# U rows, V rows and searches of a product-key expert layer: another order of the first tiles' work on one core

## The chip, the cores and the metric
One core of a Trainium2 chip runs the whole program. The metric is the device time of one execution in microseconds. Engines are named as in the profile: PE is TensorE (PEld its weight loads), DVE is VectorE, ACT is ScalarE, POOL is GpSimd, SP is SyncE, which here only issues loads and stores.

## The reference
One layer: a mixer (gated linear attention beside an mLSTM, four heads each, in chunks) and, on its result, PEER, a retrieval of experts by product keys. 1024 prompt tokens and 8 sample tokens, width 1024. The part the change touches is PEER:
```python
q = (xb @ wq).reshape(TOKEN_BLOCK, PEER_HEADS, 2, PEER_DQ // 2)
s = jnp.einsum('thcd,ckd->thck', q, subkeys)
sv, si = lax.top_k(s, PEER_TOPK)
cand = sv[:, :, 0, :, None] + sv[:, :, 1, None, :]
top_v, top_pos = lax.top_k(cand, PEER_TOPK)     # 16 of 256 pairs: eidx, one expert each
g = jax.nn.softmax(top_v)
u = u_tab[eidx]
a = jax.nn.gelu(jnp.einsum('td,thkd->thk', xb, u), approximate=False)
v = v_tab[eidx]
return jnp.einsum('thk,thkd->td', g * a, v)
```
Per token there are 8 heads x 16 experts = 128 rows of U and 128 rows of V, each of 1024 float32 numbers.

## The kernel before, in words
Tokens are cut into tiles of 128, tiles 0 to 7 for the prompt and a small tile 8 for the sample tokens. Two functions run first: one normalises and makes gates, one does the mixer for chunks 0 to 3 (C0 = 4). Then `merged` does everything else: for each prompt tile the output projection and norm ("out", "norm2"), the search (heads "q", "qT", "sc" on PE and ACT; "best", "sums", "pick" on DVE, which end in a list of indices), 128 U rows, gelu and weights, 128 V rows and the final norm; and between them the mixer for chunks 4 to 7.

A U row ("u", n, k) is one gather: POOL issues an indirect DMA (L1957) that brings, for each of the 128 tokens of tile n, the row of the U table of its k-th expert, 512 KB in all, into one of RU = 4 buffers; then DVE multiplies it with the tokens' normed rows and adds up (L2502), which frees the buffer. A V row ("v", n, k) is one gather for one token, 128 experts' rows, again 512 KB, into one of RV = 7 buffers; PE weighs and adds them up (L2127), four rows at a time, which frees four buffers. V rows of a tile need all its U rows (gelu), and U rows of a head need that head's search ("pick").

All engines walk one list, made by `merged_schedule` when the program is built; each engine takes from it its own instructions and does them strictly in the order of the list, with semaphores in between. So an item that waits on one engine holds up all that is later in the list on that engine. SP's loads and stores and POOL's gathers stand in the same list.

The list is made of slots. `rows_items` gives groups of 128 slots: group -1 (i = -1) holds U rows of tile 0 from row 21 on (the first 21 lie between the heads of tile 0's own search), group i holds the V rows of tile i, one a slot, and beside them U rows of tile i + 1, four rows ahead (V_LAG); those first four rows, `lead`, come at the end of the group before. Group 7 has V rows alone and the sample tokens' rows. The background work, that is searches and mixer, is laid over ranges of these slots by a planner: `spans` names for each chain of items a first and a last slot, counted from the start of group -1, and the items are spread evenly over the range by the table `COST`. Before, the ranges are: searches of tiles 1 to 3 in slots 64 to 200, the mixer in 200 to 448, tile 4's out, norm and search in 448 to 556; tiles 5 to 8 have one group each. The `pause` items have a cost and no instructions: they leave slots free while SP's loads come in. In a slot the background items come ahead of the rows.

Of the kernel before, what the change touches and what calls it, by code (L numbers as in the profile page):

```python
# [20 lines left out]
CHUNKS = T // P  # L21
# [12 lines left out]
SLOTS = PH * TOPK  # L34
# [458 lines left out]
C0 = 4  # L493
# [849 lines left out]
V_LAG = 4  # L1343
# [23 lines left out]
def begin_items(n):  # L1367

    order = [("tile_in", n, 0)] + [("search_in", n, 0)] if n in (0, C0) else [("tile_in", n, 0)]
    if n == C0:  # L1370
        order += [("pause", n, 0)]
    return order + [("out", n, k) for k in range(4)] + [("norm2", n, 0), ("x2_out", n, 0)]


def search_items(n, after_head, ending):

    order = [("hT", n, 0)]
    for t in range(PH + 3):
        if t >= 3:
            order += [("best", n, t - 3), ("sums", n, t - 3)]  # L1380
        if 2 <= t < PH + 2:
            order += [("sc", n, t - 2)]
        if 1 <= t < PH + 1:
            order += [("qT", n, t - 1)]
        if t < PH:
            order += [("q", n, t)]
        else:
            third = len(ending) * (t - PH) // 3
            order += ending[third:len(ending) * (t - PH + 1) // 3]
        if t >= 3:  # L1390
            order += [("pick", n, t - 3)] + after_head(t - 3)
    order += [("softmax", n, 0)]
    if n < CHUNKS:
        order += [("idxT", n, 0)]
    return order


def prepare_items(n, ending=()):
    return begin_items(n) + search_items(n, lambda hd: [], list(ending))
# [51 lines left out]
def rows_items():  # L1451

    slots = []
    for i in range(-1, CHUNKS):
        extra = {20: [("xr_in", i, 0)] if i >= 0 else []}
        if i >= 0:
            for part in range(2, 8):
                extra.setdefault(16 * part - 10, []).append(("fill", i, part))
        if 0 <= i < C0 - 2:
            extra[60] = [("h2_in", i + 2, 0)]  # L1460
        if i == CHUNKS - 1:
            extra[2] = [("spread", CHUNKS, 0), ("xr_in", CHUNKS, 0)]
            for h in range(PH):
                extra.setdefault(40 + 4 * h, []).append(("us", CHUNKS, h))
                extra.setdefault(84 + 4 * h, []).append(("vs", CHUNKS, h))
            extra[58] = [("gelu_s", CHUNKS, 0), ("weigh_s", CHUNKS, 0)]
            extra[74] = [("gelu_s", CHUNKS, 1), ("weigh_s", CHUNKS, 1)]
            extra.setdefault(120, []).append(("sum", CHUNKS, 0))
            extra.setdefault(121, []).append(("squares", CHUNKS, 0))
            extra.setdefault(124, []).extend([("final", CHUNKS, 0), ("store_y", CHUNKS, 0)])  # L1470
        for o in range(SLOTS):
            slot = list(extra.get(o, []))
            if i >= 0:
                slot.append(("v", i, o))
            k = o + V_LAG if i >= 0 else o + EARLY
            if i + 1 < CHUNKS and k < SLOTS:
                slot.append(("u", i + 1, k))
            slots.append(slot)
        lead = [[("u", i + 2, k)] for k in range(V_LAG)] if i + 2 < CHUNKS else [[]] * V_LAG
        n = i + 1  # L1480
        ends = []
        if n < CHUNKS:
            ends += [("gelu", n, 0)] + lead[0] + [("weigh", n, 0)] + lead[1] + [("wT", n, 0)]
        if i >= 0:
            ends += [("sum", i, 0), ("squares", i, 0)]
        ends += lead[2]
        if i >= 0:
            ends += [("final", i, 0), ("store_y", i, 0)]
        if n < CHUNKS:
            ends += [("fill", n, 0), ("fill", n, 1)] + lead[3]  # L1490
        slots[-1] += ends
    return slots


EARLY = 3 * (PH - 1)


def merged_schedule():

    def early_rows(hd):  # L1500
        return [("u", 0, 3 * hd + t) for t in range(3)] if hd < PH - 1 else []

    def with_rows_in(items, n):
        at = items.index(("x2_out", n, 0)) + 1
        return items[:at] + [("h2_in", n, 0)] + items[at:]

    order = with_rows_in(begin_items(0), 0) + search_items(0, early_rows, [])
    slots = rows_items()

    def chain(tiles):  # L1510
        items = begin_items(tiles[0]) if tiles else []
        for n in tiles:
            items += search_items(n, lambda hd: [], begin_items(n + 1) if n + 1 in tiles else [])
        return items

    spans = [(with_rows_in(chain(range(1, C0)), 1), SLOTS - 64, 2 * SLOTS - 56),
             (mixer_items(), 2 * SLOTS - 56, C0 * SLOTS - 64),
             (with_rows_in(prepare_items(C0), C0), C0 * SLOTS - 64, C0 * SLOTS + 44)]
    for n in range(C0 + 1, TILES):
        items = prepare_items(n)  # L1520
        lo = (n - 1) * SLOTS + (46 if n == C0 + 1 else 0)
        spans.append((with_rows_in(items, n) if n < CHUNKS else items, lo, (n - 1) * SLOTS + SLOTS - 10))
    work = [[] for _ in slots]
    for items, lo, hi in spans:
        cost = [COST.get(what, 0.0) for what, n, k in items]
        done_cost, total = 0.0, sum(cost)
        for item, c in zip(items, cost):
            work[lo + min(int((hi - lo) * done_cost / total), hi - lo - 1)].append(item)
            done_cost += c
    for background, slot in zip(work, slots):  # L1530
        order += background + slot
    for n in range(CHUNKS):
        for k in range(SLOTS):
            assert order.index(("u", n, k)) > order.index(("pick", n, k // TOPK))
    return order


def merged(nc, io, res):

    with ExitStack() as ctx:  # L1540
# [16 lines left out]
        def take(n):  # L1557
# [192 lines left out]

        ident = res["ident"]
        order = merged_schedule()
        u_turn = {(n, k): at for at, (what, n, k) in
                  enumerate([item for item in order if item[0] in ("u", "us")])}
# [879 lines left out]
```

How the kernel before makes its waits and increments, by code:

```python
    def __call__(self, ins):  # L56
        self.count += 1
        ins.then_inc(self.sem, 1)
        self.eng.wait_ge(self.sem, self.base + self.count)
        if self.mark is not None:
            self.eng.sem_inc(self.mark, 1)
# [136 lines left out]
        @block.gpsimd  # L198
        def _(pool):
            ident, mask = res["ident"], res["upper"]
            nc.gpsimd.memset(ident[:], 0.0).then_inc(ident_done, 1)
            nc.gpsimd.memset(rows[:], 0.0).then_inc(consts_done, 1)
            nc.gpsimd.memset(ones[:], 1.0).then_inc(consts_done, 1)
            nc.gpsimd.memset(mrun[:], 0.0).then_inc(consts_done, 1)
            nc.gpsimd.memset(res["eye8"][:], 0.0).then_inc(ident_done, 1)
            pool.wait_ge(ident_done, 2)
            pool.wait_ge(consts_done, 2)
            nc.gpsimd.affine_select(out=ident[:], in_=ident[:], compare_op=ALU.not_equal, fill=1.0,
                                    base=0, pattern=[[-1, P]], channel_multiplier=1).then_inc(ident_done, 1)
# [2 lines left out]
                                    base=0, pattern=[[1, P]], channel_multiplier=-1).then_inc(ident_done, 1)  # L212
            nc.gpsimd.affine_select(out=res["eye8"][:], in_=res["eye8"][:], compare_op=ALU.not_equal, fill=1.0,
                                    base=0, pattern=[[-1, NS], [1, NS]], channel_multiplier=0).then_inc(ident_done, 1)
            pool.wait_ge(hc_done, done(1))
            for g in range(NG):
                load_group(pool, io, res, g, 0)
# [1130 lines left out]
def after(eng, sem, count):  # L1350
    if count > 0:
        eng.wait_ge(sem, count)
```

## Time and profile before

| | |
|---|---|
| median of the runs | 4680.0 us (4673.32 to 4686.96, 3 runs) |
| the profiled execution | 4679.2 us, its span 4677.2 us |
| PE busy | 3341 us, 71% |
| DVE busy | 2699 us, 58% |
| POOL busy | 2279 us, 49% |
| ACT busy | 683 us, 15% |
| DMA | 1286 MB, mean 275 GB/s |

The shares are averages over stages with different limits. The merged function's first gather is at 1172 us; from there to the end lie the 2064 gathers. A position in the list is found in the trace by counting the gathers on POOL, the U reduces on DVE or the V matmuls on PE in the order of the list, since none of them is missing. Times in the rows are us from the start of the span; in a row of a timeline the first number is the start, the second the duration, and what stands in brackets is how long the engine was idle before it and what ended that.

### The profile page before, as it was taken

How to read it: one execution, taken by the hardware profiler on the slowest of the kernel's cores; microseconds unless marked ns; L12 is line 12 of the kernel's file. 1: busy time of each engine (PE TensorE's matmuls, PEld its weight loads, DVE VectorE, ACT ScalarE, POOL GpSimd, SP SyncE). 2: the span in 40 equal slices, each digit the busy share in tenths (PEclk: the TensorE clock that was granted, in tenths of full speed). 3: DMA queues.
4: the chain of work that ended last, by engine and by line, in shares of the span. 5: the costliest groups of instructions: out<-in, count | busy, mean ns of one | idle time of the engine just before them, and what ended most of it. 6: DMA issues, size and time to landing. Idle time of an engine off the chain costs nothing.

```text
span 4677.2 us, 37741 instructions
## 1 busy us (share of the span) xinstructions
PE 3341.1 (71%) x11487; PEld 1422.7 (30%) x11487; DVE 2699.0 (58%) x7500; ACT 683.1 (15%) x1389; POOL 2278.7 (49%) x2122
## 2 busy tenths in 40 slices
PE   5698989896405673988888956667576666676676
PEld 3354535354204441444344422222121121111111
DVE  4435344443869885566566644778666566656600
ACT  2122222121000000333333310000000000000000
POOL 0000000000363464566565646777677677777754
PEclk7799999897757886999899978888787788777799
DMA  4214141414485699899999989999999999999998
GB/s 156 59 39 131 40 129 41 128 41 155 157 270 193 242 348 298 321 377 320 348 317 372 329 284 401 381 383 372 342 402 377 349 397 384 376 378 375 365 329 288
DMA packets 454273, 1285.70 MB, mean 275 GB/s; under 512 B 77136, under 2 KB 160648, under 8 KB 452040
## 3 DMA queue, kind: packets, MB, share of 16 engines
q0 software_dynamic: 308768, 1129.45, 65.5%
q1 hardware_dynamic: 145320, 154.07, 10.2%
q8 instruction: 80, 1.31, 0.1%
q14 instruction: 105, 0.86, 0.1%
HBM read 1244.15 MB, written 39.20 MB: 274 GB/s over the span
## 4 chain that ended last, share of the span: by engine, by line
DMA 19%; PE 17%; POOL 15%; DVE 14%; issue 8%; SPq 3%; ACT 0%; DVEq 0%; POOLq 0%; ACTq 0%
DMA c_vb<-in_peer_v,c_idxT 13%; POOL c_ub L1957 8%; POOL c_vb L1957 8%; PE c_pj L2063 8%; PE c_acc L2127 5%; DMA c_ub<-in_peer_u,c_idx 5%; DVE c_ub L2502 4%; SPq L1871 1%; PE c_pj L1999 1%; SPq L1849 1%; DVE c_extra L2348 1%; DVE c_extra L2344 1%; DVE c_es L2350 0%; DVE c_si L2311 0%; PE c_pW L2024 0%
## 5 line engine op out<-in xcount | busy, mean ns | idle before, releaser
L2502 DVE CUSTOM_DVE_ANT_0 c_ub<-c_ub,c_h 128x1024 f32<-128x1024 f32 x1024 | 1241.6, 1224 | 829.9 <-DMA c_ub<-in_peer_u,c_idx 823.5
L2127 PE MATMUL c_acc<-c_vb,c_Z 128*32 128x512 f32 x4096 | 1189.1, 741 | 596.8 <-DMA c_vb<-in_peer_v,c_idxT 592.5
L1957 POOL DMA_INDIRECT c_ub<-in_peer_u,c_idx x1024 | 1118.6, 1092 | 721.7 <-DVE c_a L2502 404.0
L1957 POOL DMA_INDIRECT c_vb<-in_peer_v,c_idxT x1024 | 1103.0, 1077 | 576.7 <-PE c_acc L2127 313.6
L2127 PEld LDWEIGHTS c_acc<-c_vb,c_Z 128*32 128x32 f32 x4096 | 191.1, 121 | 1483.3 <-DMA c_vb<-in_peer_v,c_idxT 1153.1
L2063 PE MATMUL c_pj<-weights,c_extra 128*128 128x512 f32 (+1 forms) x1280 | 532.9, 571 | 53.9 <-DMA weights<-in_w_in 33.2
L827 PE MATMUL b_pj<-weights,b_hcB 128*128 128x512 f32 (+1 forms) x1280 | 521.6, 565 | 1.1 <-ACT b_s_v L1066 1.1
L482 POOL DMA_DIRECT2D weights<-in_w_in x40 | 36.5, 923 | 662.4 <-PE b_pj L827 648.2
L2063 PEld LDWEIGHTS c_pj<-weights,c_extra 128*128 128x128 f32 x1280 | 248.2, 198 | 327.1 <-issue 320.2
L827 PEld LDWEIGHTS b_pj<-weights,b_hcB 128*128 128x128 f32 x1280 | 246.3, 195 | 251.2 <-issue 244.1
L2024 PE MATMUL c_pW<-weights,c_extra 128*128 128x256 f32 (+1 forms) x720 | 196.6, 427 | 6.8 <-ACT c_extra L2165 6.8
L2040 PE MATMUL c_pZ<-c_subT,c_extra 128*128 128x128 f32 (+1 forms) x288 | 66.3, 369 | 142.7 <-DVE c_extra L2312 142.7
L1999 PE MATMUL c_pj<-weights,c_extra 128*128 128x512 f32 x256 | 130.5, 666 | 50.1 <-issue 36.6
L893 PE MATMUL b_pj<-weights,hTs 128*8 128x512 f32 (+1 forms) x320 | 142.9, 612 | 29.8 <-DVE b_s_gateA L1239 18.6
L2176 ACT ACTIVATE c_extra<-c_pY 128x256 f32<-128x256 f32 (+1 forms) x72 | 26.1, 362 | 914.3 <-PE c_pY L2033 914.3
L2024 PEld LDWEIGHTS c_pW<-weights,c_extra 128*128 128x128 f32 (+1 forms) x720 | 142.7, 207 | 45.8 <-issue 19.9
L2011 PE MATMUL c_pj<-ident,c_extra 128*128 128x128 f32 (+1 forms) x144 | 28.5, 376 | 135.7 <-DVE c_extra L2297 135.7
L2040 PEld LDWEIGHTS c_pZ<-c_subT,c_extra 128*128 128x128 f32 (+1 forms) x288 | 50.3, 238 | 201.1 <-issue 199.9
L2024 PE MATMUL c_pW<-c_extra 128*128 128x256 f32 (+1 forms) x432 | 105.0, 379 | 0.0
L679 POOL DMA_DIRECT2D weights<-in_w_out x1 | 0.9, 882 | 205.3 <-PE b_pj L827 205.3
L1999 PEld LDWEIGHTS c_pj<-weights,c_extra 128*128 128x128 f32 x256 | 53.8, 218 | 123.0 <-issue 123.0
L2502 DVE DVE_READ_ACCUMULATOR2_ANT c_a<- 128x1 f32 x1024 | 84.3, 82 | 0.0
(433 smaller groups left out, 3421.7 us busy)
## 6 DMA issues: line engine op xcount, KB each, us to landing
weights<-in_w_in POOLq DMA_DIRECT2D x32, 1024.0 KB, 8.1
weights<-in_w_in SPq DMA_DIRECT2D x32, 1024.0 KB, 22.9
c_ub<-in_peer_u,c_idx POOLq DMA_INDIRECT x1024, 6.3
c_vb<-in_peer_v,c_idxT POOLq DMA_INDIRECT x1024, 6.3
b_hcB<-hT_d SPq DMA_DIRECT2D x16, 512.0 KB, 5.3
b_s_C<-in_state_mlstm_c SPq DMA_DIRECT2D x8, 1024.0 KB, 12.7
out_s_c<-b_s_C SPq DMA_DIRECT2D x8, 1024.0 KB
c_extra<-hT_d SPq DMA_DIRECT2D x16, 512.0 KB, 7.3
```

What stands on the lines that cost most here:

```text
L827: last = nc.tensor.matmul(pj[g % 2][:, 0:WIDTH[g]], hc[:, b, k, :], w[g][:, k, :], start=(k == 0), stop=(k == KT - 1))
L893: last = nc.tensor.matmul(pj[g % 2][0:NS, 0:WIDTH[g]], res["hTs"][:, k, :], w[g][:, k, :], start=(k == 0), stop=(k == KT - 1))
L1849: sp.dma_start(taps[:, a_, k, 0:CONV], io["conv_w"][:, lo:lo + P].rearrange("j p -> p j"))\
L1871: sp.dma_start(w[group][:, :, at:at + width], io["w_in"].rearrange("(k p) n -> p k n", p=P) [:, :, first + h * width:first + (h + 1) * wid ...
L1957: nc.gpsimd.indirect_dma_start(out=out, out_offset=None, in_=io[table], in_offset=bass.IndirectOffsetOnAxis(ap=at, axis=0)).then_inc(loade ...
L1999: last = nc.tensor.matmul(pj[half][0:rows, :], src, wout[:, kt, half * 512:(half + 1) * 512], start=(kt == 0), stop=(kt == KT - 1))
L2024: last = nc.tensor.matmul(pW[0:rows, 0:2 * DK], hT[:, kt, 0:rows], from_wq[:, k * 2 * DK:(k + 1) * 2 * DK], start=(kt == 0), stop=(kt == K ...
L2040: last = nc.tensor.matmul(pZ[0:rows, c * NK:(c + 1) * NK], qT[:, c, 0:rows], subT[:, c, :], start=True, stop=True)
L2063: last = nc.tensor.matmul(pj[g_ % 2][:, 0:WIDTH[g_]], hc[:, b, kt, :], w[g_][:, kt, :], start=(kt == 0), stop=(kt == KT - 1))
L2127: last = nc.tensor.matmul(acc[half][j * SUB:(j + 1) * SUB, :], Z[:, lo:lo + SUB], vb[:, turn % RV, half * 512:(half + 1) * 512], start=(s ...
L2344: last = nc.vector.tensor_tensor(hot[0:rows, c], bc(pi[0:rows, c, :], 2, TOPK), bc(iota[0:rows, :], 1, TOPK), ALU.is_equal)
L2502: nc.vector.tensor_tensor_reduce(ub[:, turn % RU, :], ub[:, turn % RU, :], h2[:, b, :], 1.0, 0.0, ALU.mult, ALU.add, a[:, b, k:k + 1]).the ...
```

## The change
It alters three things of the list, and nothing of any instruction.
1. The searches of tiles 1 to 3 go from slots 64 to 200 to slots 120 to 236: tile 0's U rows in group -1 (rows 21 to 127, slots 0 to 106) have none of their items beside them.
2. In group 0 the U rows of tile 1 start at slot 24 instead of four rows ahead (LATE = 24), and their 128 rows are spread over the 104 slots that are left, two in one slot of some; the four lead rows at the end of group -1 are gone. Group 0 still ends with tile 2's lead rows.
3. The mixer goes from slots 200 to 448 to slots 236 to 468, tile 4's search from 448 to 556 to 468 to 556. All later ranges stay.

```diff
@@ -1472,11 +1472,15 @@
             slot = list(extra.get(o, []))
             if i >= 0:
                 slot.append(("v", i, o))
+            if i == 0:
+                slot += [("u", 1, k) for k in range(SLOTS) if LATE + k * (SLOTS - LATE) // SLOTS == o]
+                slots.append(slot)
+                continue
             k = o + V_LAG if i >= 0 else o + EARLY
             if i + 1 < CHUNKS and k < SLOTS:
                 slot.append(("u", i + 1, k))
             slots.append(slot)
-        lead = [[("u", i + 2, k)] for k in range(V_LAG)] if i + 2 < CHUNKS else [[]] * V_LAG
+        lead = [[("u", i + 2, k)] for k in range(V_LAG)] if 0 <= i < CHUNKS - 2 else [[]] * V_LAG
         n = i + 1
@@ -1493,6 +1497,7 @@
 EARLY = 3 * (PH - 1)
+LATE = 24
@@ -1513,9 +1518,9 @@
-    spans = [(with_rows_in(chain(range(1, C0)), 1), SLOTS - 64, 2 * SLOTS - 56),
-             (mixer_items(), 2 * SLOTS - 56, C0 * SLOTS - 64),
-             (with_rows_in(prepare_items(C0), C0), C0 * SLOTS - 64, C0 * SLOTS + 44)]
+    spans = [(with_rows_in(chain(range(1, C0)), 1), SLOTS - 8, 2 * SLOTS - 20),
+             (mixer_items(), 2 * SLOTS - 20, C0 * SLOTS - 44),
+             (with_rows_in(prepare_items(C0), C0), C0 * SLOTS - 44, C0 * SLOTS + 44)]
```

## Rows read from the trace of the kernel before
**Rows 1.** Busy time by stretch of the span; columns as in its first line.
```profile
core 0: us, PE busy (x) PEld busy (x) DVE busy (x) ACT busy (x) POOL busy (x), PEclk, DMA share, GB/s
1273.00:1379.00 106.00, 5.25 (x13) 2.03 (x11) 69.08 (x113) 0.00 (x0) 68.56 (x56) 0.55 0.83 276
1379.00:1512.00 133.00, 63.84 (x231) 49.09 (x232) 116.07 (x351) 7.23 (x18) 59.21 (x47) 0.72 0.63 204
1512.00:1558.00 46.00, 25.34 (x113) 19.60 (x111) 31.11 (x122) 5.68 (x12) 0.99 (x3) 0.83 0.24 90
1558.00:1787.00 229.00, 148.38 (x622) 82.10 (x622) 202.76 (x644) 12.92 (x35) 155.87 (x144) 0.79 0.92 334
...
1890.00:2741.00 851.00, 736.73 (x2806) 359.25 (x2805) 542.83 (x1452) 318.03 (x541) 519.99 (x458) 0.93 0.94 335
2741.00:3095.00 354.00, 212.74 (x697) 69.47 (x698) 213.25 (x560) 15.02 (x41) 224.80 (x218) 0.77 0.98 371
```
**Rows 2.** Waits, 1273 to 1379 us: us in total, times, longest us.
```profile
POOL c_ub L1957 <- DVE c_a L2502: 28.9, 30, 1.6
DVE c_ub L2502 <- DMA c_ub<-in_peer_u,c_idx: 37.8, 47, 1.7
```
**Rows 3.** Timeline of POOL, the gather behind tile 0's first V row.
```profile
1557.97 1.88 POOL L1957 DMA_INDIRECT c_ub<-in_peer_u,c_idx  x1 [44.71 <-DVE c_a L2502]
```
**Rows 4.** Timeline of DVE, the reduce of tile 0's U row 84.
```profile
1382.72 1.23 DVE L2502 CUSTOM_DVE_ANT_0 c_ub<-c_ub,c_h 128x1024 f32<-128x1024 f32 x1 [0.63 <-DMA c_ub<-in_peer_u,c_idx]
```
**Rows 5.** Timeline of DVE, two U reduces back to back.
```profile
1402.11 1.22 DVE L2502 CUSTOM_DVE_ANT_0 c_ub<-c_ub,c_h 128x1024 f32<-128x1024 f32 x1
1403.26 1.22 DVE L2502 CUSTOM_DVE_ANT_0 c_ub<-c_ub,c_h 128x1024 f32<-128x1024 f32 x1
```
**Rows 6.** Timeline of DVE: tile 1's norm, heads' first maxima, tile 3's index copy.
```profile
1394.57 1.28 DVE L2291 TENSOR_TENSOR c_extra<-c_extra,c_pj 128x512 f32<-128x512 f32 x2
...
1399.77 1.28 DVE L2297 SCALAR_TENSOR_TENSOR c_extra<-c_extra,c_stat 128x1024 f32<-128x1024 f32 x1
...
1416.64 0.49 DVE L2308 MAX8 c_sv<-c_pZ 128x8 f32<-128x128 f32 x2
...
1542.10 0.50 DVE L2308 MAX8 c_sv<-c_pZ 128x8 f32<-128x128 f32 x2 [12.74 <-PE c_pZ L2040]
...
1550.74 0.49 DVE L2308 MAX8 c_sv<-c_pZ 128x8 f32<-128x128 f32 x2
...
1795.93 0.28 DVE L2496 CAST c_idxT<-c_pY 128x128 uint32<-128x128 f32 x1
```
**Rows 7.** Waits of DVE, 1558 to 1787 us, then 1379 to 1787 us.
```profile
DVE c_ub L2502 <- DMA c_ub<-in_peer_u,c_idx: 17.9, 13, 3.1
DVE c_sv L2308 <- PE c_pZ L2040: 1.8, 1, 1.8
...
DVE c_ub L2502 <- DMA c_ub<-in_peer_u,c_idx: 31.2, 23, 5.3
DVE c_sv L2308 <- PE c_pZ L2040: 14.5, 2, 12.7
```
**Rows 8.** Mixer: PE's and POOL's waits, the first weights' wait, a V group on PE.
```profile
PE c_pW L2111 <- DVE c_extra L2457: 60.6, 15, 5.6
...
PE c_acc L2127 <- DMA c_vb<-in_peer_v,c_idxT: 2.9, 3, 1.4
...
POOL c_vb L1957 <- PE c_acc L2127: 134.2, 40, 20.7
...
PE c_pj L2063 <- DMA weights<-in_w_in: 33.2, 1, 33.2
...
1883.17 1.92 PE L2127 MATMUL c_acc<-c_vb,c_Z 128*32 128x512 f32 x16
```
**Rows 9.** PE's wait for V rows, 2700 to 2966 us; tile 6's V rows.
```profile
PE c_acc L2127 <- DMA c_vb<-in_peer_v,c_idxT: 79.7, 37, 14.0
...
4066.00:4422.00 356.00, 242.31 (x739) 52.90 (x737) 230.13 (x570) 9.74 (x33) 274.82 (x252) 0.77 0.99 376
```

## The prediction
> **What bounds the kernel now.** I read the table by stretch first, because the share of busy time over the whole span mixes stages with different limits [rows 1]. Positions are written (group, slot): group -1 is the 128 slots of tile 0's U rows, group i the 128 slots of tile i's V rows. The stretch borders were found by counting the gathers in program order: 1379 us is (-1, 64), 1558 us the first steady slots of group 0, 1787 us (0, 72), 2741 us (2, 64), 3095 us (3, 44). The reader is to see four limits in turn.
> In 1273 to 1379 us U rows run alone: 56 gathers in 106 us, 1.89 us a row, with DVE at 65% and the DMA engines at 83%. The limit is the ring of four U buffers: POOL waits for a reduce to free a buffer before it may issue the next gather, and DVE waits for that gather [rows 2].
> From 1379 us the searches of tiles 1 to 3 join in, and DVE sets the pace: it is busy 116 of 133 us, 31 of 46 us and 203 of 229 us. The weak spot is 1512 to 1558 us, with the DMA engines at 24%: tile 0's V rows wait in POOL's queue behind a tile 1 U gather, which sits 44.7 us for a buffer, because DVE has a backlog of search ahead of the reduce [rows 1, 3].
> From 1890 to 2741 us (the mixer for chunks 4 to 7) the DMA share is 0.94, which looks like a full machine. The waits say otherwise: PE is busy 737 of 851 us, waits 2.9 us for V rows and 60.6 us for the mixer's own chain on DVE, while POOL waits 134 us for PE to free V buffers [rows 1, 8]. PE, with the mixer's chain, is the limit there.
> From 2741 us on the DMA engines are full (0.98), and PE waits 79.7 us for V rows [rows 1, 9]; tile 6's V rows with tile 7's U rows take 356 us for 256 rows at 0.99, 1.39 us a row [rows 9].
>
> **The change part by part.** Nothing is added or taken away as work: the same 2064 gathers, searches and mixer steps are put in another order. All before (-1, 64) is the same, so the sum begins at 1379 us.
> **Tile 0's U rows alone.** 43 rows are left. At 1.89 us each they take 81.4 us. The last row ahead of them has its reduce at 1382.7 us [rows 4]; the last reduce then ends near 1382.7 + 81.4 + 1.2 = 1465.3 us. Before, search work lay between these reduces. In exchange DVE stands idle for 81.4 less 43 reduces at the back-to-back distance of 1.15 us [rows 5], 32 us.
> **Start of the search.** It now sits in slots 120 on, behind these reduces. Tile 1's norm takes 6.5 us (1394.57 to 1401.05) and from there to its first search maximum 15.6 us pass, transpose, query and scores on PE [rows 6]: first maximum at 1487.4 us. The gelu of tile 0 and the first fills lie beside this on ACT; they may cost 3 us, and I leave that to the range. V gathers no longer stand behind a tile 1 U row, so seven V rows are loaded by then.
> **Slots (0, 0) to (0, 23), V and search.** By the planner's costs 32 of the chain's 116 slots are 101 of its 366 units; less 18.9 for the tile's begin, 2.4 for hT and 13.2 to fill the pipeline, at 12.4 units a head, that is 5.4 heads. A head takes DVE 8.64 us when nothing is beside it (1542.10 to 1550.74) [rows 6]: 46.7 us, to 1534 us. The 24 V rows hide under that, as a V group of four rows costs PE 1.92 us [rows 8]. If PE's order made each head wait for a V group as well, it would be some 60 us.
> **Slots (0, 24) to (0, 107), V, U and search.** 104 U rows of tile 1 fall in these 84 slots (two in one slot out of about four). DVE has 18.6 heads x 8.64 = 160.7 us, two norms 13.0 us and 104 reduces x 1.15 = 119.6 us: 293 us. The 188 rows need 188 x 1.39 = 261 us of DMA, so DVE is the limit. How much it will idle the trace doesn't show; the nearest row is 1558 to 1787 us, where it waited 17.9 + 1.8 us in 229 us [rows 7]. Scaled to the longer stretch that is 28 us; the ends are 0 and 58 us (3.1 us, the longest wait of that row, once for each head). So 321 us, and the search ends at 1855 us. Before, it ended at 1796 us [rows 6]. Shift: **+59 us**, with 36 more slots and 64 more gathers done (36 V, 28 U).
> **The mixer's stretch, 232 slots in place of 248.** The wait of PE for the first weights, 33.2 us [rows 8], stays: SP issues those loads behind the end of the searches in both. 16 V rows fewer lie between the steps. As PE limits, they are worth 16 x 1.92 / 4 = 7.7 us. If DMA limited, the 24 rows fewer (16 V, 8 U) would be worth 24 x 1.39 = 33 us, and nothing at the other end. I take **-8 us**, from PE's waits.
> **Tile 4's search, 88 slots in place of 108.** 40 rows fewer, and DMA is full: 40 x 1.39 = **-56 us** (-45 us if the reload of the output weights, for which the planner's pause shrinks from 21 to 17 slots, is late). At (3, 44) both orders are at the same point, and what follows is the same.
> **Waits that move.** Queued behind the V gathers on POOL are U gathers and the other way round, and PE's V groups stand in order behind the scores of the search, which wait for DVE. That loop exists before too; in the new dense slots it has 1.24 U rows a slot instead of one. Tile 2's and 3's rows of h2, which SP loads at (0, 60) and (1, 60), are stored about (0, 35) and (0, 74), ahead of that.
> **Sum.** +59 - 8 - 56 = -5 us against the profiled execution's 4679.2 us (its span is 4677.2 us; the median of the runs is 4680.0 us, 0.8 us above): some **4675 us**. The gain in group -1 is nearly all given back, since the rows that were moved forward were taken for the larger part from a stretch where PE limits and they cost little.
>
> **The rivals.**
> One: DVE runs the dense slots almost without gaps. For it: in 1558 to 1787 us its waits are 13 in number and 3.1 us at most [rows 7], and a denser supply of U rows gives it more to do. Idle 8 us in place of 28: 4655 us.
> Two: the mixer's stretch shrinks by its DMA. For it: DMA share 0.94 [rows 1]; against it: PE's 2.9 us of waiting for V rows [rows 8]. -33 us in place of -8: 4650 us.
> Three, slower: PE, DVE and POOL go in lockstep in (0, 24) to (0, 107): POOL's V gather waits for PE, PE's V group stands behind a head's scores, these wait for DVE, and DVE waits for a U gather that is queued behind that V gather. Place: once in each of 18.6 heads; price 3.1 us [rows 7], 58 us in place of 28: +30, 4705 us. It decides from some 47 us of idle time, 2.5 us a head.
> Four: U rows and search did well together before, and taking them apart wastes DVE. DVE waited 31.2 + 14.5 us between 1379 and 1787 us [rows 7]. If as much remained beside the work of now (43 + 104 reduces 169 us, 24 heads 207 us, three norms 19 us), and the 32 us of idle in the U rows and the 15.6 us of the start came on top, the search would end at 1379 + 395 + 46 + 48 = 1868 us, 13 us later than I have it: 4688 us. Beside this stands a rule of the Trainium skill, Perfetto Trace Analysis, section Optimization Strategy: where the limiting engine changes over time, interleaving those regimes may help. The change takes one such pair apart (a ring-limited stretch and a DVE-limited one) and makes another (V rows and search), so by the rule alone it goes either way; the trace agrees with it as far as DVE, 65% busy with U rows alone, is 87% with both [rows 1].
> That the change doesn't do what it says, V rows of tile 0 not beginning earlier, would need tile 0's gelu to be late; nothing on ACT is in its way for long.
>
> **How the numbers follow.** Forecast 0.38 (4675, its own range 4662 to 4692), one 0.17 (4655), two 0.14 (4650), three 0.17 (4705), four 0.14 (4688). About 0.3%, 14 us, is what a measurement of this kernel can tell from no change: 4666 to 4694 is "the same". Faster: most of one and two and a tail of the forecast, 0.33. Slower: three, and a tail of four, 0.22. Same: 0.45. For 8 in 10 the range runs from 4638 us (rivals one and two in part together, idle near its lower end) to 4712 us (idle at its upper end with a slower start).
>
> **What the profile of after would show.** 43 U gathers 1.89 us apart to some 1460 us, and no POOL wait of tens of microseconds at the first V rows; the first search maximum of tile 1 near 1487 us; the search's last index copy near 1855 us; a mixer stretch as long as before within 10 us, with PE's waits for V rows still near nothing; (3, 44) near 3090 us; later tiles at 1.39 us a row. Wrong if the index copy comes before 1835 or after 1880 us, or if the mixer's stretch is shorter by 25 us or more, which would make DMA its limit.

## The result and the profile after

| | before | after |
|---|---|---|
| median of the runs (lowest to highest) | 4678.2 us (4658.5 to 4695.0) | 4698.5 us (4686.9 to 4708.0) |
| the profiled execution, its span | 4679.2, 4677.2 us | 4688.1, 4686.1 us |

The ratio is 1.0039, with an interval of 1.0024 to 1.0054: the changed kernel is slower by some 18 us, where 5 us faster was forecast. The changed kernel run a second time (e11 below) gave 1.0039 [1.0017, 1.0062].

Line numbers behind the diff are 5 higher in the changed kernel (L2111 is L2116, L2127 is L2132). The last point that both orders reach by the same code is the reduce of tile 0's U row 84: 1382.7 us before, 1380.4 us after. From there on, by the starts of the same instructions in both traces:

| from, to | before | after | difference | the same in e11 | forecast |
|---|---|---|---|---|---|
| U row 84, tile 3's index copy (end of the searches) | 413.2 | 468.5 | +55 | +55.6 | +59 |
| index copy, last of the mixer's 16 steps | 958.5 | 964.5 | +6 | -0.5 | -8 |
| last mixer step, gather (3, 64) | 397.0 | 347.1 | -50 | -44.1 | -56 |
| gather (3, 64), last V group | 1515.8 | 1515.7 | 0 | +2.0 | 0 |
| sum | | | **+11** | **+13** | -5 |

Both sums lie in what the interval of the ratio allows (11 to 25 us), at its lower end. Of the mixer's term and tile 4's only the sum is firm: -44 in both profiles, where -64 was forecast. How it splits between the two moves by 6 us from one profile of the same kernel to the other, so single differences of that size in the mixer mean little below.

The table by stretch (columns as in its first line) answers to [rows 1]:
```profile
core 0: us, PE busy (x) PEld busy (x) DVE busy (x) ACT busy (x) POOL busy (x), PEclk, DMA share, GB/s
1273.00:1376.70 103.70, 4.34 (x11) 1.60 (x9) 68.42 (x111) 0.00 (x0) 69.88 (x56) 0.53 0.84 278
1376.70:1459.00 82.30, 0.00 (x0) 0.00 (x0) 53.52 (x88) 0.00 (x0) 49.55 (x44) 0.50 0.82 274
1487.00:1534.00 47.00, 41.42 (x246) 27.40 (x246) 44.48 (x193) 4.75 (x14) 24.07 (x25) 0.98 0.74 257
1534.00:1849.00 315.00, 197.61 (x823) 111.47 (x824) 286.43 (x898) 17.63 (x46) 203.46 (x184) 0.79 0.90 320
1912.00:2813.00 901.00, 768.89 (x2848) 375.10 (x2848) 537.63 (x1467) 326.41 (x555) 496.08 (x444) 0.91 0.91 318
2813.00:3110.00 297.00, 175.45 (x608) 60.15 (x612) 183.74 (x497) 12.77 (x33) 188.48 (x175) 0.74 0.97 367
4073.00:4430.00 357.00, 242.15 (x746) 53.05 (x741) 230.90 (x572) 10.05 (x34) 274.31 (x252) 0.79 0.99 376
```
The mixer and tile 4's search of before, cut at the same two instructions:
```profile
1858.00:2754.00 896.00, 774.18 (x2912) 375.91 (x2911) 551.72 (x1487) 325.82 (x556) 533.05 (x471) 0.92 0.94 335
2754.00:3097.00 343.00, 208.27 (x682) 65.18 (x682) 208.33 (x535) 12.94 (x34) 221.87 (x214) 0.77 0.99 376
```
Row by row: 44 U gathers now run alone at the pace of before (1.87 us each, PE without an instruction). The dense slots keep DVE 91% busy. The mixer has 27 gathers fewer beside it (444 for 471) and yet takes 5 us more (901 for 896; in e11 895, which is as long as before), with less on the DMA engines (0.91 for 0.94). Tile 4's stretch has 39 gathers fewer and is 46 us shorter. Tile 6 is as before.

Timeline of POOL after (start, duration, idle time before and what ended it): the last U gather that runs alone, the first and seventh V gather of tile 0, and the eighth.
```profile
1456.77 1.77 POOL L1962 DMA_INDIRECT c_ub<-in_peer_u,c_idx  x1 [0.84 <-DVE c_a L2507]
1458.85 0.97 POOL L1962 DMA_INDIRECT c_vb<-in_peer_v,c_idxT  x1 [0.30 <-issue]
...
1466.34 0.94 POOL L1962 DMA_INDIRECT c_vb<-in_peer_v,c_idxT  x1 [0.31 <-issue]
1493.37 1.13 POOL L1962 DMA_INDIRECT c_vb<-in_peer_v,c_idxT  x1 [26.09 <-PE c_acc L2132]
```
The 44.71 us of [rows 3] are gone; POOL waits 26.1 us for PE instead, with seven V rows loaded. Timeline of DVE after: tile 0's weights, tile 1's first maximum, tile 3's index copy.
```profile
1482.48 0.29 DVE L2512 TENSOR_TENSOR c_weight<-c_ga,c_g 128x128 f32<-128x128 f32 x1 [12.17 <-ACT c_ga L2247]
1487.10 0.50 DVE L2313 MAX8 c_sv<-c_pZ 128x8 f32<-128x128 f32 x2 [4.33 <-PE c_pZ L2045]
...
1848.86 0.28 DVE L2501 CAST c_idxT<-c_pY 128x128 uint32<-128x128 f32 x1
```
Waits of the mixer after, 1912 to 2813 us (total, times, longest), which answer to [rows 8], and below them two rows of before (1858 to 2754 us):
```profile
POOL c_vb L1962 <- PE c_acc L2132: 231.8, 48, 34.9
...
PE c_pW L2116 <- DVE c_extra L2462: 63.5, 15, 6.1
...
PE c_pj L2068 <- DMA weights<-in_w_in: 34.6, 1, 34.6
PE c_pj L2068 <- issue: 28.6, 4, 9.8
...
DVE c_extra L2424 <- DMA c_extra<-in_ml_norm_g: 20.9, 2, 10.5
```
```profile
DVE c_extra L2419 <- DMA c_extra<-in_ml_norm_g: 17.7, 3, 9.7
...
PE c_pj L2063 <- issue: 15.4, 4, 7.9
```
The mixer's chain and the first weights are as before. What is new stands before the projections c_pj, which read the weights: 28.6 us for 15.4, put down to "issue", that is to nothing that the profile shows. These waits stand where a new head's weights are due. In some of these steps (3 and 7 after, 3, 7 and 11 before) DVE waits for the next head's norm gains, two loads of 128 KB, the second `in_ml_norm_g`, which SP issues behind the weights.

**The mixer step by step.** The 16 steps (4 heads x 4 chunks) are cut at the add that ends each (DVE, L2457, after L2462), step 0 at the first projection. Head h's 9.4 MB of weights (10 DMAs) are issued in steps 4h - 2 and 4h - 1 and are first used in step 4h - 1, by the projection for step 4h. T1 and T2 mark the steps in which the V rows of tile 0 and of tile 1 end.

| step | 0 | 1 | 2 | 3 | 6 | 7 | 9 | 10 | 11 | other seven | sum |
|---|---|---|---|---|---|---|---|---|---|---|---|
| before | 88.2 | 52.8 | 60.9 T1 | 51.3 | 51.7 | 73.1 | 51.8 | 52.8 | 63.4 T2 | 351.2 | 896.9 |
| after | 96.8 T1 | 51.4 | 51.9 | 63.1 | 49.5 | 66.5 | 59.0 T2 | 50.8 | 65.1 | 347.0 | 901.1 |

The 16 slots fewer do show: a plain step falls from some 52 to 51 us. Against it stand step 0 (+9, it now holds tile 0's end), step 3 (+12) and step 9 (+7, tile 1's end), less step 2 (-9) and step 7 (-7). Step 3 in the trace after: PE's wait in it, SP's issues of the weights ahead of it, and the DMA engines in 40 slices of 1.6 us from 2112 to 2176 us.
```profile
2141.79 1.03 PE L2095 MATMUL c_pZ<-c_extra 128*128 128x257 f32 x4
2152.15 6.18 PE L2068 MATMUL c_pj<-weights,c_extra 128*128 128x512 f32 x8 [9.33 <-issue]
```
```profile
2071.31 17.46 SPq L1876 DMA_DIRECT2D weights<-in_w_in  x5
...
2093.63 42.94 SPq L1876 DMA_DIRECT2D weights<-in_w_in  x5
```
```profile
DMA  9999999999999999999999999996000699999999
GB/s 394 395 399 387 397 394 385 391 396 395 394 396 396 390 382 357 388 397 390 402 390 392 397 394 375 374 361 172 14 0 0 148 307 358 307 330 361 415 397 417
```
The DMA engines run at some 390 GB/s until 2155 us; PE stands from 2143 to 2152 us, frees no V buffer, and so the engines fall to nothing just behind it: both lose. In the kernel before the second five loads of the same head were out in 26 us, and the same projection started with no wait in brackets:
```profile
2034.45 25.93 SPq L1871 DMA_DIRECT2D weights<-in_w_in  x5
```
```profile
2091.94 7.13 PE L2063 MATMUL c_pj<-weights,c_extra 128*128 128x512 f32 x16
```
The last load that this projection reads landed 39.6 us into step 3 after, just ahead of the projection's start (39.7 us); before, it landed 16.9 us into the step and was read at 32.6 us.

### The profile page after: what moved, and what is told of

It reads as the page before. It is cut to its first block, busy times and chain, and to the rows that moved or that the text cites. A ratio compares the mean times of both kernels' runs of the same rounds, so it can differ in the third digit from the quotient of the medians.

```text
span 4686.1 us, 37733 instructions
## 1 busy us (share of the span) xinstructions
PE 3298.9 (70%) x11487; PEld 1411.2 (30%) x11487; DVE 2696.4 (58%) x7500; ACT 683.8 (15%) x1389; POOL 2278.8 (49%) x2122
## 4 chain that ended last, share of the span: by engine, by line
DMA 18%; PE 18%; DVE 16%; POOL 15%; issue 8%; SPq 1%; ACT 1%; DVEq 0%; POOLq 0%; ACTq 0%
DMA c_vb<-in_peer_v,c_idxT 11%; PE c_pj L2068 8%; POOL c_ub L1962 8%; POOL c_vb L1962 7%; DMA c_ub<-in_peer_u,c_idx 6%; PE c_acc L2132 5%; DVE c_ub L2507 5%; SPq L1854 1%; PE c_pj L2004 1%; DVE c_extra L2353 1%; DVE c_extra L2349 1%; PE c_pW L2029 1%; DVE c_es L2355 1%; DVE c_si L2316 1%; DVE c_si L2324 1%
## 5 line engine op out<-in xcount | busy, mean ns | idle before, releaser
L2132 PE MATMUL c_acc<-c_vb,c_Z 128*32 128x512 f32 x4096 | 1158.1, 737 | 574.1 <-DMA c_vb<-in_peer_v,c_idxT 569.8
L2132 PEld LDWEIGHTS c_acc<-c_vb,c_Z 128*32 128x32 f32 x4096 | 187.6, 120 | 1430.0 <-DMA c_vb<-in_peer_v,c_idxT 1099.3
L2045 PE MATMUL c_pZ<-c_subT,c_extra 128*128 128x128 f32 (+1 forms) x288 | 65.1, 363 | 132.4 <-DVE c_extra L2317 132.4
L2181 ACT ACTIVATE c_extra<-c_pY 128x256 f32<-128x256 f32 (+1 forms) x72 | 26.1, 362 | 867.2 <-PE c_pY L2038 867.2
L2004 PEld LDWEIGHTS c_pj<-weights,c_extra 128*128 128x128 f32 x256 | 53.2, 216 | 122.7 <-issue 122.7
L2016 PEld LDWEIGHTS c_pj<-ident,c_extra 128*128 128x128 f32 (+1 forms) x144 | 24.3, 262 | 207.0 <-DVE c_extra L2302 202.2
```

The lines of the kernel that those rows point to most:

```text
L2004: last = nc.tensor.matmul(pj[half][0:rows, :], src, wout[:, kt, half * 512:(half + 1) * 512], start=(kt == 0), stop=(kt == KT - 1))
L2016: last = nc.tensor.matmul(pj[kt // 4][:, (kt % 4) * P:(kt % 4) * P + rows], h2p[0:rows, kt * P:(kt + 1) * P], ident[0:rows, 0:rows], start ...
L2045: last = nc.tensor.matmul(pZ[0:rows, c * NK:(c + 1) * NK], qT[:, c, 0:rows], subT[:, c, :], start=True, stop=True)
L2132: last = nc.tensor.matmul(acc[half][j * SUB:(j + 1) * SUB, :], Z[:, lo:lo + SUB], vb[:, turn % RV, half * 512:(half + 1) * 512], start=(s ...
```

## The experiments

**What a slot of the mixer costs (e1, e2, e3).** The forecast priced it by PE, at 7.7 us for 16 slots (0.48 us each), the second rival by DMA. e1 takes 20 more slots from the changed kernel's mixer, e2 gives it 20 more in front, e3 gives the kernel before 20 more behind.
```diff
# e1, on the changed kernel
-             (mixer_items(), 2 * SLOTS - 20, C0 * SLOTS - 44),
+             (mixer_items(), 2 * SLOTS - 20, C0 * SLOTS - 64),
# e2, on the changed kernel (searches now in slots 120 to 216)
-             (mixer_items(), 2 * SLOTS - 20, C0 * SLOTS - 44),
+             (mixer_items(), 2 * SLOTS - 40, C0 * SLOTS - 44),
# e3, on the kernel before
-             (mixer_items(), 2 * SLOTS - 56, C0 * SLOTS - 64),
+             (mixer_items(), 2 * SLOTS - 56, C0 * SLOTS - 44),
```


> The changed kernel, but the mixer's range ends at slot 448 as before the change, not 468: 212 slots in place of 232, tile 4's search gets its 108 slots back; searches and U rows of tile 1 stay as changed. Theory (PE with the mixer's chain limits the mixer's stretch, so rows in it are nearly free): 20 V and 20 U rows leave that stretch, which gets shorter by 20 x 0.48 = 10 us only, and go to a stretch where the DMA engines are full, 40 x 1.2 to 1.4 = 47 to 56 us: about 40 us slower than the changed kernel, 1.012 of the kernel before; the mixer's stretch from the searches' end to the last mix stays within 12 us of the changed kernel's 964 us. Rival (the DMA engines limit the mixer's stretch): what leaves one stretch costs the same in the other, no difference, 1.004 of the kernel before.

> The changed kernel, but the searches of tiles 1 to 3 are packed into slots 120 to 216 in place of 236, and the mixer gets 216 to 468, 252 slots in place of 232. Theory (DVE limits the searches, PE the mixer): some 25 U rows of tile 1 leave the searches' stretch, 25 x 1.15 = 29 us off DVE there, and cost the mixer's stretch 20 V rows x 0.48 = 10 us on PE: 19 us faster than the changed kernel, 1.000 of the kernel before; the searches end near 1820 us. Rival (DMA limits the mixer's stretch): 45 rows x 1.39 = 62 us are added there and 29 us taken off: 33 us slower than the changed kernel, 1.011.

> The kernel before, with one part of the change alone: the mixer's range ends at slot 468 and not 448 (268 slots in place of 248), tile 4's search has 88 slots. Searches, U rows and the mixer's first slot as before. Theory (PE limits the mixer): 20 V rows more in it cost 10 us, 40 rows fewer behind it save 47 to 56 us: 40 us faster than before, ratio 0.991, unless the DMA engines, at 0.94 there, fill up first: then 20 us of it are left, 0.996. Rival (DMA limits): no difference, 1.000.

| | slots | mixer us | step 3 | step 7 | step 11 | ratio to before |
|---|---|---|---|---|---|---|
| e1 | 212 | 867.6 | 55.0 | 58.7 | 50.1 | 1.0051 [1.0030, 1.0072] |
| after | 232 | 901.1 | 63.1 | 66.5 | 65.1 | 1.0039 [1.0024, 1.0054] |
| e2 | 252 | 937.1 | 65.3 | 62.6 | 63.2 | 1.0046 [1.0028, 1.0064] |
| before | 248 | 896.9 | 51.3 | 73.1 | 63.4 T2 | 1 |
| e3 | 268 | 935.4 | 67.2 | 68.5 | 68.3 | 0.9998 [0.9979, 1.0017] |

A slot is worth 1.7 to 1.9 us in all three, far above 0.48, and near what it gives back in tile 4's stretch (46 us for 20 slots, 2.3 us). So borders moved there change little: e1 was expected nearer 1.012 by the theory and e3 near 0.991; both came as the rival had them (1.004 and 1.000). e2 came between its theory (1.000) and its rival (1.011). In e1 31 of the 33.5 us that the mixer gets shorter lie in steps 3, 7 and 11, where weights are due; in e3 the three together are 16 of 38.5 us longer, and the rest is spread over other steps. PE's waits ahead of c_pj go the same way: e1 (1926 to 2794 us), then e3 (1869 to 2804 us).
```profile
PE c_pj L2068 <- issue: 4.8, 1, 4.8
```
```profile
PE c_pj L2063 <- issue: 39.5, 4, 14.9
```
**The weights themselves (e5, e6).** Heads 1 to 3 load an eighth of their weights, so what these kernels compute for them is not the reference's result: e5 in the changed kernel, e6 in the one before.
```diff
+                ks = slice(0, KT if h == 0 else 1)
-                    sp.dma_start(w[group][:, :, at:at + width],
+                    sp.dma_start(w[group][:, ks, at:at + width],
```


> The changed kernel, with the mixer's weights for heads 1 to 3 loaded for one of their eight row blocks only (1.2 MB in place of 9.4 MB at each change of head; the other blocks keep head 0's numbers, so what the mixer of chunks 4 to 7 computes for these heads is not the reference's). Theory (at a change of head the weights' load shares the DMA engines with the rows, and the step waits for it; elsewhere in the mixer PE limits): the steps before a change, 63.1, 66.5 and 65.1 us in the changed kernel, fall to some 52 us like their neighbours, the mixer from first projection to last mix from 901 to 865 us, ratio 0.996. Rival (these steps wait for the state, whose store must be done before the next head's state is loaded into the same place): they stay above 60 us, the mixer loses under 12 us, ratio 1.002.

> The kernel before with the same small weights for heads 1 to 3 (same part of the computation changed). Theory: of its steps 3, 7 and 11 (51.3, 73.1 and 63.4 us, the last with the end of tile 1's V rows in it) the second falls to 52 and the third to 60 us; the mixer from 897 to 873 us, ratio 0.995. The kernel before would then gain less from small weights than the changed one (24 against 36 us), because its tile ends lie in the steps in which the weights come in and give them time. Rival (state, not weights): under 12 us, and the same in both.

e5 gave 0.9926 [0.9904, 0.9948] of the kernel before, e6 0.9931 [0.9902, 0.9960]: with small loads **no difference between the two orders is left**, though these intervals alone leave room for some 17 us either way. Their profiles are closer: from U row 84 to the end e5 is 4 us longer than e6, where the full loads gave 11 and 13. The mixer takes 863 us in e5 and 875 in e6 (865 and 873 by the theory), so the loads cost 38 us in the changed order (32 by e11) and 22 in the old one. Steps 3, 7 and 11 are 52.2, 53.0 and 53.2 us in e5, PE's wait for weights before c_pj and DVE's for the gains are gone, and the same ten loads go out in 30 us in place of 60:
```profile
2073.12 9.72 SPq L1877 DMA_DIRECT2D weights<-in_w_in  x5
2088.91 20.05 SPq L1877 DMA_DIRECT2D weights<-in_w_in  x5
```
With them this small, the changed order's mixer is 12 us shorter than the old one's (863 for 875); from the searches' end on, as the forecast counts, it is 5 us shorter (930 for 935), near the forecast -8.

**The dense slots (e4).** `LATE = 24` becomes `LATE = 8`, which thins the second half of group 0 (1.07 U rows a slot).

> The changed kernel with tile 1's U rows let in 8 slots behind tile 0's V rows and not 24 (1.07 U rows a slot in place of 1.24). Theory (DVE limits the searches' stretch and has the same work whatever the order): searches end within 5 us of the changed kernel's 1849 us, ratio as the changed kernel's, 1.004. Rival (the dense U rows make DVE, PE and POOL wait for each other): with fewer rows a slot DVE's waits for U rows, 18.5 us in the changed kernel, fall by half, and it is some 10 us faster, 1.002. Other rival (V rows alone beside the search were an advantage): slower by 10 us, 1.006.

From U row 84 the searches end after 479 us, 10 us later than in the changed kernel: twice the 5 us that the theory allowed, and what the last rival says. That rival's ratio, 1.006, did not come: 1.0028 [1.0009, 1.0048] shows no difference from the changed kernel. The density of these slots is no loss: DVE's wait for U rows does not fall with fewer rows a slot, 19.5 us in e4 against 18.5 after. The row of after, 1534 to 1849 us:
```profile
DVE c_ub L2507 <- DMA c_ub<-in_peer_u,c_idx: 18.5, 11, 3.5
```
**The start of the mixer (e7, e8).** SP loads the convolution's taps behind the first head's weights in place of ahead of them: e7 in the changed kernel, e8 in the one before.
```diff
-    order += [("w_in", 0, g) for g in range(NG)] + [("gates_in", x, 0) for x in range(2)] + [("state_in", 0, 0), ("tail_in", 0, 0)]
+    order += [("w_in", 0, g) for g in range(NG)] + [("gates_in", x, 0) for x in range(2)] + [("state_in", 0, 0), ("tail_in", 0, 0), ("taps_in", 0, 0)]
```


> The changed kernel, with the 18 loads of the convolution's taps (elements of 4 bytes, 48 us on SP) issued behind the mixer's first weights, gates and states and not ahead of them. Theory (PE's wait for the first weights, 34.6 us, is SP's issue of the taps): the first projection comes 25 to 32 us sooner after the searches' end (63.5 us in the changed kernel, some 35 us here), and the whole, since PE limits what follows, by as much, ratio 0.998. Rival (the time comes back in the first step, which needs the taps, or the weights' load slows the rows by as much): within 8 us of the changed kernel, 1.002 or more.

> The kernel before with the taps' loads behind the first weights in the same way. Theory: 25 to 30 us faster than before, ratio 0.994. Rival as for the changed kernel: within 8 us of the kernel before, 0.998 or more.

The rival was right: in e7 the first projection comes 17 us earlier after the searches (46.6 us for 63.5), and step 0 is 19 us longer (115.8 for 96.8). e7 is 1.0035 [1.0016, 1.0054], e8 0.9992 [0.9970, 1.0015]. Timeline of PE in e7, the first projection and the wait in step 0 that took most of the gain back:
```profile
1905.12 8.65 PE L2072 MATMUL c_pj<-weights,c_extra 128*128 128x512 f32 x16 [15.83 <-DMA weights<-in_w_in]
...
1987.18 5.15 PE L2072 MATMUL c_pj<-weights,c_extra 128*128 128x512 f32 x8 [16.48 <-ACT c_extra L2212]
```
In the changed kernel that last wait is 4.97 us; step 0 of the kernel before has none there.

**Fewer rows where weights load (e9, e10).** The planner gets a cost for the loading steps, so that rows go elsewhere: e9 on the changed kernel (11 to 12 slots there), e10 on the one before. e11 is the changed kernel again.
```diff
+            pad = [("pad", m, g)] if x % C1 != C1 - 1 else []
-            return [("p", x, 2 * g), ("p", x, 2 * g + 1)] + more
+            return pad + [("p", x, 2 * g), ("p", x, 2 * g + 1)] + more
```


> The changed kernel, with the planner giving the mixer's steps in which the next head's weights are loaded 11 or 12 slots in place of 14, and the others 15. All work is done; only the spread of the rows over the mixer's steps differs. Theory (the weights' load and the rows compete for the DMA engines in those steps, PE limits the others at 0.48 us a slot): the steps ahead of a change of head fall from 63 to 66 us to some 56 us, the others rise by 0.5 us, the mixer gets 18 to 22 us shorter, ratio 0.999. Rival (the others, at 15 slots, become limited by DMA as in the kernel with 268 slots): they rise by 2 us each, 18 us in all, no gain, ratio 1.004.

> The kernel before with the same pads: 12 or 13 slots in steps with a load of weights, 16 in the others. Theory: only its step 7 and a part of step 11 waited for weights, 22 us in all, of which some 12 us go; the other steps reach the 16 slots at which the kernel with 268 slots took 54 us a step and not 52, 9 x 2.3 = 21 us: 9 us slower than before, ratio 1.002. Rival (steps with more slots cost PE's 0.48 us only): 8 us faster, 0.998.

A miss: steps 3, 7 and 11 fall by 2 to 3 us each in e9 (60.7, 63.1, 63.3) and others rise (step 9 to 66.8, with more rows at tile 1's end); mixer 908.7, ratio 1.0065 [1.0045, 1.0084]. PE's wait for the weights did fall, from 28.6 to 8.2 us, all of it in step 11; in steps 3 and 7 PE now waits 15.9 us ahead of the head's last projection for DVE, and DVE 14.2 and 12.0 us for the gains behind the weights. e10 is 1.0008 [0.9991, 1.0025], its mixer 903.6 us, with step 3 at 61.1 for 51.3. e11 repeats after within 2 us in nearly every step (mixer 895.3; steps 3 and 7: 61.9, 66.7). Yet what step 3 waits for is not the same: the projection that waited 9.33 us for weights after has no wait, and the head's last projection waits as long for the gains. PE, then DVE, in e11:
```profile
2172.73 6.19 PE L2068 MATMUL c_pj<-weights,c_extra 128*128 128x256 f32 x16 [8.51 <-DVE c_extra L2426]
```
```profile
2171.70 0.43 DVE L2424 TENSOR_TENSOR c_extra<-c_extra 128x256 f32<-128x256 f32 x1 [14.12 <-DMA c_extra<-in_ml_norm_g]
```

**Where the tile ends lie (e12 to e16).** A tile's end makes its step some 9 us longer (60.9 us for some 52). In the kernel before, tile 0's falls into step 2, while weights load, and step 3 has no wait. Theory A: a tile's end shelters the load. The borders of searches, mixer and tile 4 are moved together: in e12 12 slots earlier and in e14 32 slots earlier than after, in e13 16 slots later than before. e15 is e14 with `LATE = 4`; e16 is e14 with pads for all chunks but 2 and 3.
```diff
# e14, on the changed kernel (e12: 32 and 56 in place of 52 and 76)
-    spans = [(with_rows_in(chain(range(1, C0)), 1), SLOTS - 8, 2 * SLOTS - 20),
-             (mixer_items(), 2 * SLOTS - 20, C0 * SLOTS - 44),
-             (with_rows_in(prepare_items(C0), C0), C0 * SLOTS - 44, C0 * SLOTS + 44)]
+    spans = [(with_rows_in(chain(range(1, C0)), 1), SLOTS - 8, 2 * SLOTS - 52),
+             (mixer_items(), 2 * SLOTS - 52, C0 * SLOTS - 76),
+             (with_rows_in(prepare_items(C0), C0), C0 * SLOTS - 76, C0 * SLOTS + 44)]
# e13, on the kernel before
-             (mixer_items(), 2 * SLOTS - 56, C0 * SLOTS - 64),
+             (mixer_items(), 2 * SLOTS - 40, C0 * SLOTS - 48),
```


> The changed kernel with all three borders of the background work 12 slots earlier: searches of tiles 1 to 3 in slots 120 to 224, mixer 224 to 456 (232 slots as before), tile 4's search 456 to 556. Nothing else moves; only the place of the tile ends inside the mixer does: tile 0's end from step 0 to step 1, tile 1's end from step 9 to step 10, a step in which a head's weights are loaded. Theory (a tile's end is free where weights are loaded, and paid for, with the weights' wait as well, where not): step 9 falls from 59 to 51 us, step 10 rises from 51 to 60, step 11 falls from 65 to some 52; net -13 us in the mixer against 901 us. The searches' end comes earlier by up to 12 slots' worth of rows (some 15 us), and tile 4's stretch gets as much longer at the full DMA rate (27 us), so the whole is near the changed kernel, within 10 us. Rival (the place of the tile end has nothing to do with the weights' wait; the wait is set by how many rows lie in the loading steps): step 11 stays at 62 to 66 us, the mixer within 5 us of 901, the whole 5 to 15 us slower than the changed kernel.

> The kernel before with all three borders of the background work 16 slots later: searches of tiles 1 to 3 in slots 80 to 216, mixer 216 to 464 (248 slots as before), tile 4's search 464 to 556. Tile 0's V rows now end early in step 1 of the mixer (before: in step 2, at the loads of the second head's weights), tile 1's at the end of step 9 (before: step 11). Theory A (a tile's end shelters the weights' loads): step 1 rises from 53 to some 60, step 2 falls from 61 to some 54, step 3 rises from 51 to some 62 since the wait for weights appears; step 9 rises from 52 to 60, step 11 stays at 63: the mixer 14 to 18 us longer than 897. Theory B (the tile ends have nothing to do with it): step 3 stays at 51 to 53, step 11 falls from 63 to some 54, the mixer within 5 us of 897. Of the whole both expect little, since the borders' move gives some 16 slots' worth of rows from one full stretch to another: within 15 us of before, A some 15 us slower than B.

> The changed kernel with all three borders of the background work 32 slots earlier: searches of tiles 1 to 3 in slots 120 to 204, mixer 204 to 436 (232 slots as before), tile 4's search 436 to 556. Tile 0's V rows now end at the same item of the mixer as in the kernel before (step 2, at the loads of the second head's weights), tile 1's in step 11. Theory A (a tile's end shelters the weights' loads): step 0 falls from 97 to 88, step 2 rises to some 60, step 3 falls from 63 to 51, step 9 falls from 59 to 51, step 11 stays at some 62: the mixer some 883 us instead of 901. Theory B (the tile ends have nothing to do with it): step 3 stays at 60 to 63, and the mixer within 5 us of 901. The searches end some 30 us earlier in both, unless DVE, which is the limit there, keeps them at the same time (then 32 slots of rows fewer lie beside them and DVE is freer of reduces: some 35 us earlier), and tile 4's stretch gets 32 slots, some 75 us, longer, so the whole is some 20 to 40 us slower than the changed kernel by B and 5 to 20 by A.

> e14 with tile 1's U rows from slot 4 on (LATE = 4) in place of slot 24, so that they come at 1.03 a slot: 58 gathers lie in steps 2 and 3 (from chunk 2's first projection item to chunk 4's), as many as in the kernel before, where e14 has 62. Tile 0's end stays in step 2. Theory A with a count of rows (the weights' 9.4 MB and the rows go through the same DMA; what they need over PE's own time is the wait, and a tile's pause between the loads' issue and their use counts against it): step 3 falls from 62 to 51 to 56 us. Theory B (the tile end has no part in it; 58 rows without a pause gave 68 us in e13): step 3 at 62 or more.

> e14 with a pad of the planner's cost (4 units, no instructions) ahead of each pair of projection items of all chunks but 2 and 3, so that the two steps in which the second head's weights load keep 57 gathers (18 between the first and the last load) in place of 62 (24); the other steps get the rows. Tile 0's end lies at the last of these loads, still in step 2 or 3. Theory A with the count of rows: step 3 falls from 62 to 52 to 56 us, or, where the tile's end falls into step 3 itself, to at most 60 with the end's 9 us in it and step 2 at 52. Theory B: step 3 at 62 or more.

| | slots | step 0 | 1 | 2 | 3 | 7 | 9 | 10 | 11 | mixer us | ratio to before |
|---|---|---|---|---|---|---|---|---|---|---|---|
| e12 | 232 | 87.9 | 57.8 T1 | 50.6 | 64.2 | 66.8 | 52.5 | 62.2 T2 | 57.3 | 897.2 | 1.0021 [1.0002, 1.0040] |
| e13 | 248 | 88.1 | 61.0 T1 | 51.5 | 67.6 | 69.6 | 50.4 | 57.9 T2 | 69.6 | 917.2 | 0.9990 [0.9970, 1.0011] |
| e14 | 232 | 87.7 | 53.2 | 62.9 T1 | 62.1 | 66.8 | 52.9 | 51.4 | 66.4 T2 | 903.6 | 1.0103 [1.0072, 1.0134] |
| e15 | 232 | 85.4 | 52.2 | 61.3 T1 | 59.7 | 66.9 | 53.3 | 51.6 | 66.4 T2 | 890.9 | one time, 4721.5 |
| e16 | 232 | 92.2 | 48.8 | 51.1 T1 | 70.3 | 70.4 | 53.6 | 51.7 | 72.4 T2 | 917.8 | one time, 4734.0 |

e13 came as A has it: with the tile end out of step 2, step 3 rises from 51.3 to 67.6 us, and the mixer takes 20 us more for the same 248 slots. Step 3's three waits there are 5.4 and 1.6 us for weights and 4.0 us behind the gains. The DMA engines of e13, 2082 to 2146 us, now show the same hole:
```profile
DMA  9999999999999999999999999999999999200058
GB/s 396 393 396 394 387 403 387 403 387 401 387 402 385 394 405 385 360 379 380 394 396 393 399 406 394 403 376 360 379 404 388 396 390 332 80 7 5 0 92 269
```
e14 and e15 bring tile 0's end to the same item as in the kernel before, and step 3 stays at 62.1 and 59.7 us, against A's number. But the wait for weights is gone there, as A has it: the projection that waited 9.33 us after waits 0.41 us in e14 and nothing in e15. What is left is PE's 8.1 and 8.5 us ahead of the last projection, behind DVE's 14.5 and 12.2 us for the gains. PE, then DVE, in e14:
```profile
2116.18 3.67 PE L2068 MATMUL c_pj<-weights,c_extra 128*128 128x512 f32 x8 [0.41 <-issue]
...
2136.45 6.19 PE L2068 MATMUL c_pj<-weights,c_extra 128*128 128x256 f32 x16 [8.08 <-DVE c_extra L2426]
```
```profile
2135.42 0.43 DVE L2424 TENSOR_TENSOR c_extra<-c_extra 128x256 f32<-128x256 f32 x1 [14.48 <-DMA c_extra<-in_ml_norm_g]
```
So neither theory holds as it was put. What step 3 waits for is whichever of SP's loads for the next head is late at its use: a group of weights, or the gains behind them. In step 3 of the kernel before DVE waits 2.6 us for the gains and PE not at all ahead of c_pj. e16 misses (70.3 us, with the tile's end 47 us into step 2), and e12 gains 3 of the 13 us expected in steps 9 to 11. The gathers do not sort these runs: by the trace 56 lie in steps 2 and 3 after, 58 in the kernel before and in e13, 59 in e15, 61 in e14. Why these loads are in time at step 3 of the kernel before, and late there in the changed one and in e13 to e15, stays open.

## Why the prediction was wrong, step by step

**Tile 0's U rows alone, Start of the search.** Right. From U row 84 to U row 127, start to start: 82.3 us (81.4 forecast); first maximum 106.7 us behind U row 84 (104.7). Of the gelu's 3 us, left to the range, 2.42 us show: so long PE stands for tile 0's weights (c_weight), which DVE makes behind the gelu, and the first head's scores come behind that on PE.
```profile
1482.83 0.33 PE L2056 MATMUL c_pk<-ident,c_weight 128*128 128x128 f32 x1 [2.42 <-DVE c_weight L2512]
```

**Slots (0, 0) to (0, 23), Slots (0, 24) to (0, 107).** Right: the search ends at 1848.9 us (1855), 468.5 us behind U row 84 (472.3). DVE was idle 28.6 of the 315 us from 1534 us on, 18.5 of them waiting for U rows (28 taken; 8 the first rival's, 58 the third's). The lockstep of the third rival isn't there, nor the loss of the fourth. The reading that the gain in group -1 is given back here was right as well: +55 us.

**The mixer's stretch, 232 slots in place of 248.** This is the step that failed: -8 forecast, +6 measured and -0.5 in e11, against bounds of -33 to 0. "As PE limits" was read from sums over 851 us: PE's 2.9 us of waiting for V rows against a DMA share of 0.94. Both are true, but the loads for the next head were put at nothing. They come through the same DMA engines as the rows, and the waits for them aren't waits for V rows: in the kernel before, 15.4 us of PE's stand in the row of c_pj as "issue" and 17.7 us of DVE's in the row of the gains, which I had not read. By e5 and e6 these loads cost the old order 22 us and the changed one 32 to 38. With the loads small, the stretch does what was forecast (-5 us by its own borders). The bounds also took for granted that the stretch only gets shorter; it was moved as well, against the V rows of tiles 0 and 1. In the old kernel a move by 16 slots, with the number of slots unchanged, made the mixer 20 us longer (e13). That the move is what makes the loads late in the changed kernel is not shown: moved back by 12 and 32 slots (e12, e14) its mixer takes 897 and 904 us, the same as unmoved (901 and 895).

**Tile 4's search, 88 slots in place of 108.** Right in kind, too large by 6 us (-50 for -56) or, by e11, by 12 (-44). In e5 against e6 it is -46, so the weights show no part in that. DMA is not quite full any more (0.97 at 367 GB/s, before 0.99 at 376), since the search, packed into fewer slots, now holds up PE. Waits of PE after, 2813 to 3110 us:
```profile
PE c_acc L2132 <- DMA c_vb<-in_peer_v,c_idxT: 88.7, 42, 11.8
...
PE c_pZ L2045 <- DVE c_extra L2317: 16.8, 3, 11.1
...
PE c_pY L2052 <- DVE c_idx L2357: 9.9, 1, 9.9
```
The same three before, 2754 to 3097 us:
```profile
PE c_acc L2127 <- DMA c_vb<-in_peer_v,c_idxT: 119.6, 61, 14.0
...
PE c_pY L2047 <- DVE c_idx L2352: 4.4, 1, 4.4
...
PE c_pZ L2040 <- DVE c_extra L2312: 2.6, 2, 1.5
```
The search's part rose from 7.0 to 26.7 us (26.3 in e11) while the wait for rows fell by 31 us. That these waits are what is missing is read from the rows; no run took them away.

**Sum.** The forecast -5 and the measured +11 differ by 14 us in the mixer's term, 6 in tile 4's and -4 in the search's; by e11 (+13) by 8, 12 and -3, with 2 in what follows. The second rival's price by DMA, 33 us for 16 slots, was nearer to the 1.7 to 1.9 us a slot of e1 to e3 than the forecast's 0.48; but the shorter time that it drew from this did not come either, since the stretch with 16 slots fewer is no shorter.

## What to carry to other kernels

A stretch in which PE is busy 87% of the time and the DMA engines 0.94 need not have one price for a row: cut it into its periods and price the rows of each by what limits there, above all in those where a large transfer must arrive by a fixed step. Read the waits put down to "issue" before the instructions that use such a transfer, and the waits for what is issued behind it in the same queue: in e9, e14 and e15 one wait went and the other took its place. To learn what a transfer costs an order, shrink it on both sides of the change, as e5 and e6 do. When a stretch is both moved and shortened, try the move alone, and profile one kernel twice before reading differences of a few microseconds in a part of it.

## What the runs showed of the hardware

The issue of a load on SP is not of fixed length. The ten weight loads for head 1 took SP 55 us in the changed kernel (median 5.7 us each, longest 11.9), 28 us in the kernel before (median 2.5) and 4 us with an eighth of the bytes (median 0.4); the rows shown above, which take in SP's waits between the issues, come to 60 and 30 us, and 43 before. The DMA share was 1.04 over these issues both before and after, so full DMA engines alone don't set it. Gathers that wait for nothing follow each other every 1.24 us on POOL (0.94 us and a gap of 0.30), against 1.87 us where U buffers are the limit. And PE, idle for 193 us until 1470 us after and, in the 82 us of U rows alone, at a granted clock of 0.50 (the 1.2 GHz level), had 0.77 on average in the first 10 us of the search's work and 0.98 (2.4 GHz) from 1487 to 1534 us. Before, idle for 123 us, it had 0.74 in its first 16 us: the longer pause in group -1 cost the search nothing that these rows show.
